# The PEER layer's queries, choice of experts and experts in one block, with another order of the picks

## The diff under test

Both blocks become one, without a barrier between. Beside the queries VectorE picks the keys of the first tile alone; the scores of the three other tiles are kept. The experts work in steps of two slots (`GROUP = 2`) with a software pipeline from step to step (a step's weights are made at the start of the next step), and a timetable puts the picks (`late`) and choices of later tiles in pieces between these steps. 12 slots have room in place of 16; the first four are free beside the queries, and the gathers into the others wait for the last scores. GpSimd reads the ids where they lie, without a copy. All loops of this layer are unrolled.

```diff
 HP = 2 * PH
 SLOTS = PH * TOPK
-ROWS = 16
-GROUP = 4
-
-def peer(m, o_ch):
-    nc = m.nc
-    with ExitStack() as c:
-        sb = lambda n, s, d=F32: c.enter_context(nc.sbuf_tensor(n, s, d))
-        h_tok = sb("peer_h_tok", [P, TT, D])
-        choice = Choice(m, c)
-        cross_out_peer_in(m, o_ch, h_tok, choice)
-        m.clear_signals()
-        peer_experts(m, h_tok, choice)
-
+ROWS = 12
+SOON = 4
+GROUP = 2
 PART = PH // 2
 PARTS = TT * 2
-EARLY = TT - 1
+PER_PART = PART * TOPK
+ROUNDS = TT * SLOTS // GROUP
+GROUPS_TILE = SLOTS // GROUP
+CHOICE_STEPS, LATE_STEPS = 8, 4
...
+        self.late_i = m.at(30.75, "peer_late_i", [P, LATE, TOPK], U32)
+        self.late = m.at(32, "peer_late", [P, TT - 1, HP, KEYS])
...
+def timetable():
+
+    work = [("choice", 1)]
+    for t in range(1, TT):
+        work += [("late", t, 0), ("late", t, 1), ("choice", 2 * t), ("late", t, 2), ("late", t, 3), ("choice", 2 * t + 1)]
+    turns, h = [], 0
+    for n, item in enumerate(work):
+        while h < 4 + 9 * n:
+            turns.append(None)
+            h += 1
+        turns.append(item)
+        h += CHOICE_STEPS if item[0] == "choice" else LATE_STEPS
+    return turns + [None] * (ROUNDS + 3 - h)
...
+        h_tok = m.at(0, "peer_h_tok", [P, TT, D])
...
+        sc = m.at(56, "peer_sc", [P, RING, KEYS])
+        sc2 = m.at(58, "peer_sc2", [P, 2, KEYS])
+        top_i = m.at(59, "peer_top_i", [P, 2, TOPK], U32)
+        keys = m.at(60, "peer_keys", [P, HP, KEYS])
+        q = m.at(68, "peer_q", [P, RING, SEQ])
+        gain = m.at(76, "peer_gain", [P, D])
+        first_scratch = [m.at(76 + 4 * n, f"peer_scratch{n}", [P, PART * TOPK * TOPK]) for n in range(3)]
+        rms = RootMean(m, c, "peer_norm", 89.5, 2)
         out = PlainOut(m, c, "xa_out", DT, o_ch, None, h, lambda k: m.col("norm_ffn", k), rms, h_tok)
+        experts = Experts(m, c, h_tok, choice)
...
+        all_units = u0 + HP
+        ORDER = []
+        for x in range(HP + 1):
+            ORDER += [("q", x)] if x < HP else []
+            ORDER += [("s", x - 1)] if x >= 1 else []
+        turns = timetable()
...
         def _(pool):
             pool.iota(choice.count[:, :], [[1, TOPK]], base=0, channel_multiplier=0,
                       allow_small_or_imprecise_dtypes=True).then_inc(choice.count_made, 1)
             split_weights(m, pool, DT + HP)
+            for j in range(TT * SLOTS):
+                if j == SOON:
+                    pool.wait_ge(scores_done, HP)
...
+            for what, x in ORDER:
+                s = x % RING
+                if what == "q":
+                    pe.wait_ge(m.w_split, u0 + x + 1)
+                    if x >= RING:
+                        pe.wait_ge(q_copied, x - RING + 1)
+                    column(m, pe, s, h, m.banks[LOWER + s][:, :], out.turn.ready if x == 0 else None).then_inc(m.w_used, 1)
+                else:
+                    pe.wait_ge(q_copied, x + 1)
+                    if x >= RING:
+                        pe.wait_ge(scores_read, x - RING + 1)
+                    for t in range(TT):
+                        mm = pe.matmul(m.banks[UPPER + s][:, t * KEYS:(t + 1) * KEYS], q[:, s, t * P:(t + 1) * P],
+                                       keys[:, x, :], start=True, stop=True)
+                    mm.then_inc(scores_done, 1)
+            pe.wait_ge(scores_read, HP)
+            for step_no in range(ROUNDS + 3):
+                experts.tensor(pe)
...
+                if (what, x) == ("s", HP // 2 + 3):
+                    choice.scalar(act, 0)
+            for item in turns:
+                if item is None:
+                    experts.scalar(act)
+                elif item[0] == "late":
+                    for n in range(LATE_STEPS):
+                        experts.scalar(act)
+                else:
+                    for n in range(4):
+                        experts.scalar(act)
+                    choice.scalar(act, item[1])
+                    for n in range(CHOICE_STEPS - 4):
+                        experts.scalar(act)
...
+            alone = lambda: None
+            for p in range(HP // 2):
+                s = (2 * p) % RING
+                dve.wait_ge(scores_read, 2 * p + 2)
+                best_16(dve, step, 2, lambda r: sc[:, s + r, :], lambda r: sc2[:, r, :],
+                        lambda r: choice.top_v[:, 0, 2 * p + r, :], lambda r: top_i[:, r, :], alone)
+                dve.sem_inc(sc_free, 2)
+                step(dve.tensor_copy(choice.top_f[:, 0, 2 * p:2 * p + 2, :], top_i[:, :, :]))
+                if p == HP // 4 - 1:
+                    choice.vector(dve, step, 0, [x[:, :] for x in first_scratch], alone)
             choice.vector_gates(dve, step, 0)
+            dve.wait_ge(m.w_split, all_units)
+            between = lambda: experts.vector(dve, step)
+            for item in turns:
+                if item is None:
+                    between()
+                elif item[0] == "late":
+                    choice.vector_late(dve, step, item[1], item[2], scratch[1][:, 0:LATE * KEYS], between)
+                else:
+                    choice.vector(dve, step, item[1], scratch, between)
+                    choice.vector_gates(dve, step, item[1])
...
+class Experts:
...
+        places = [90 + 8 * n for n in range(10)] + [60, 68]
+        self.rows = [m.at(kb, f"peer_row{n}", [P, 2 * D]) for n, kb in enumerate(places)]
+        self.diag = m.at(170, "peer_diag", [P, 2 * GROUP, P])
...
+    def gpsimd(self, pool, j):
+        t, slot = divmod(j, SLOTS)
+        if slot % PER_PART == 0:
+            pool.wait_ge(self.choice.ids_ready, 2 * t + slot // PER_PART + 1)
+        if j >= ROWS:
+            pool.wait_ge(self.row_used, j - ROWS + 1)
+        pool.indirect_dma_start(self.rows[j % ROWS][:, :], None, self.m.ins["peer_uv"],
+                                bass.IndirectOffsetOnAxis(ap=self.choice.ids[:, t, slot:slot + 1], axis=0))\
+            .then_inc(self.loaded[j % ROWS], 16)
+
+    def vector(self, dve, step):
+        h = self.dve_at
+        self.dve_at += 1
+        if h >= GROUPS_TILE + 1 and h % GROUPS_TILE == 1:
+            self.vector_sum(dve, step, h // GROUPS_TILE - 1)
+        if h >= GROUPS_TILE + 2 and h % GROUPS_TILE == 2:
+            self.vector_last(dve, h // GROUPS_TILE - 1)
+        if 1 <= h <= ROUNDS:
+            g = h - 1
+            t, first = divmod(g * GROUP, SLOTS)
+            dve.wait_ge(self.acts_ready, g + 1)
+            dve.tensor_tensor(self.weight[:, g % 4, :], self.acts[:, g % 4, :],
+                              self.choice.gates[:, t, first:first + GROUP], ALU.mult).then_inc(self.weight_ready, 1)
+        if h < ROUNDS:
+            for r in range(GROUP):
+                j = h * GROUP + r
+                s = j % ROWS
+                dve.wait_ge(self.loaded[s], 16 * (j // ROWS + 1))
+                dot = dve.tensor_tensor_reduce(self.rows[s][:, 0:D], self.rows[s][:, 0:D], self.h_tok[:, j // SLOTS, :],
+                                               1.0, 0.0, ALU.mult, ALU.add, self.dots[:, h % 4, r:r + 1])
+            dot.then_inc(self.dots_ready, 1)
...
+    def scalar(self, act):
+        h = self.act_at
+        self.act_at += 1
+        if 1 <= h <= ROUNDS:
+            g = h - 1
+            act.wait_ge(self.weight_ready, g + 1)
+            for r in range(GROUP):
+                j = g * GROUP + r
+                if j >= 2 * GROUP:
+                    act.wait_ge(self.row_used, j - 2 * GROUP + 1)
+                act.activation(self.diag[:, j % (2 * GROUP), :], self.m.ident[:, :], ACT.Copy,
+                               scale=self.weight[:, g % 4, r:r + 1]).then_inc(self.diag_ready, 1)
+        if h < ROUNDS:
+            act.wait_ge(self.dots_ready, h + 1)
+            act.activation(self.acts[:, h % 4, :], self.dots[:, h % 4, :], ACT.Gelu).then_inc(self.acts_ready, 1)
...
+    def tensor(self, pe):
+        h = self.pe_at
+        self.pe_at += 1
+        if not 1 <= h <= ROUNDS:
+            return
+        for r in range(GROUP):
+            j = (h - 1) * GROUP + r
+            t, slot = divmod(j, SLOTS)
+            pe.wait_ge(self.diag_ready, j + 1)
+            for half in range(2):
+                mm = pe.matmul(self.m.banks[2 * t + half][:, :], self.diag[:, j % (2 * GROUP), :],
+                               self.rows[j % ROWS][:, D + half * 512:D + (half + 1) * 512],
+                               start=(slot == 0), stop=(slot == SLOTS - 1), skip_group_check=True)
+            mm.then_inc(self.row_used, 1)
...
```

More of the change, by code:

```diff
@@ L2480, in __init__ @@
     def __init__(self, m, c):
-        nc = m.nc
         self.m = m
-        sb = lambda n, s, d=F32: c.enter_context(nc.sbuf_tensor(n, s, d))
         sem = lambda n: m.sem(c, n)
[L2485 to L2498, removed]
+        self.gates = m.at(16, "peer_gates", [P, TT, SLOTS])
+        self.ids = m.at(18, "peer_ids", [P, TT, SLOTS], U32)
+        self.top_v = m.at(20, "peer_top_v", [P, TT, HP, TOPK])
```

(108 more changed lines are left out.)

152 lines of the change are left out of this document (12 added, 140 removed).

## The computation

```python
def peer_ffn(h, wq, sub_keys, u_table, v_table):
    q = (hf @ wq).reshape(t, PEER_HEADS, 2, PEER_HALF)
    sc = jnp.einsum('thpd,hpnd->thpn', q, sub_keys).astype(jnp.float32)
    top_v, top_i = lax.top_k(sc, PEER_TOPK)
    cand = (top_v[:, :, 0, :, None] + top_v[:, :, 1, None, :]).reshape(t, PEER_HEADS, kk)
    cand_id = (top_i[:, :, 0, :, None] * PEER_N_KEYS + top_i[:, :, 1, None, :]).reshape(t, PEER_HEADS, kk)
    best_v, best_pos = lax.top_k(cand, PEER_TOPK)
    expert_id = jnp.take_along_axis(cand_id, best_pos, axis=-1)
    gate = jax.nn.softmax(best_v, axis=-1)
    ...
        u = jnp.take(u_table, eb, axis=0)
        act = jax.nn.gelu(jnp.einsum('phkd,pd->phk', u, xb).astype(jnp.float32), approximate=False)
        wgt = (gb * act).astype(v_table.dtype)
        return jnp.einsum('phk,phkd->pd', wgt, jnp.take(v_table, eb, axis=0))
```

## Baseline

| what | before |
|---|---|
| device time, median of 3 | 2969.45 us |
| the profiled execution: its time, its span | 2968.68 us, 2967.0 us |
| busy share of the span: PE, DVE, POOL, ACT | 82%, 54%, 51%, 22% |
| gathers of expert rows (software_dynamic) | 73728 packets, 536.90 MB |
| first and last gather issued by POOL | 1658.4 and 2918.8 us |
| chain that ended last: gathers, PE bank L2844 | 22%, 7% of the span |

### Its profile

One profiled execution on the slowest core, in us unless ns is written; L12 is line 12 of the kernel. 1 busy time (PEld: TensorE's weight loads), 2 busy tenths in 40 slices (PEclk: granted clock), 3 DMA queues, 4 the chain that ended last, 5 costly groups with the idle time before them and its releaser, 6 DMA issues. The chain is left out here.

```text
span 2967.0 us, 30627 instructions
## 1 busy us (share of the span) xinstructions
PE 2428.2 (82%) x9128; PEld 1594.9 (54%) x9128; DVE 1591.2 (54%) x3290; ACT 641.4 (22%) x1623; POOL 1526.7 (51%) x1089
## 2 busy tenths in 40 slices
PE   8999689997899979598799477776868687777776
PEld 6887567786778649487478233332323233333332
DVE  1266793325324558630228575757575665657554
ACT  2111333215321310222322111212111121112111
POOL 6776546680467530466266445454545454554552
PEclk9999889997899979799899689898989898898999
DMA  3332002230122200023121699999999999999997
GB/s 132 92 93 84 1 1 78 78 100 8 51 79 91 71 1 1 8 93 119 43 94 57 263 421 422 422 422 417 422 422 422 421 404 422 422 422 412 422 422 299
DMA packets 103710, 641.78 MB, mean 216 GB/s; under 512 B 12608, under 2 KB 12992, under 8 KB 37952
## 3 DMA queue, kind: packets, MB, share of 16 engines
q0 software_dynamic: 73728, 536.90, 43.6%
q1 hardware_dynamic: 29888, 103.72, 11.2%
HBM read 638.48 MB, written 2.10 MB: 216 GB/s over the span
## 5 line engine op out<-in xcount | busy, mean ns | idle before, releaser
L2844 PE MATMUL bank<-peer_rows,peer_diag 128*128 128x512 f32 x2048 | 977.5, 637 | 314.4 <-ACT peer_diag L2821 309.8
L2844 PEld LDWEIGHTS bank<-peer_rows,peer_diag 128*128 128x128 f32 x2048 | 408.9, 204 | 883.7 <-issue 494.2
L2782 DVE CUSTOM_DVE_ANT_0 peer_rows<-peer_rows,peer_h_tok 128x1024 f32<-128x1024 f32 x512 | 620.5, 1225 | 443.1 <-DMA peer_rows<-in_peer_uv,peer_at 429.8
L2767 POOL DMA_INDIRECT peer_rows<-in_peer_uv,peer_at x512 | 608.2, 1188 | 287.7 <-issue 112.3
L206 POOL TENSOR_TENSOR w_parts<-ring,zero 128x1024 fp32r<-128x1024 f32 x164 | 310.8, 1895 | 337.9 <-PE bank L283 129.4
L209 POOL TENSOR_TENSOR w_parts<-ring,w_parts 128x1024 fp32r<-128x1024 f32 x164 | 399.0, 2433 | 30.0 <-POOL w_parts L206 30.0
L2814 ACT ACTIVATE peer_acts<-peer_dots 128x4 f32<-128x4 f32 x128 | 26.3, 205 | 934.6 <-DVE peer_dots L2782 934.6
L2757 POOL COPY peer_at<-peer_ids 128x4 uint32 x128 | 39.4, 308 | 328.3 <-PE bank L2844 327.1
L2821 ACT ACTIVATE peer_diag<-ident,peer_weight 128x128 f32<-128x128 f32 x512 | 163.9, 390 | 46.7 <-DVE peer_weight L2787 45.0
L259 PE MATMUL bank<-ssm_h_high,w_parts 128*128 128x512 f32 x512 | 158.1, 390 | 0.8 <-DVEq L642 0.8
L259 PEld LDWEIGHTS bank<-ssm_h_high,w_parts 128*128 128x128 f32 x512 | 96.2, 188 | 21.0 <-DVEq L642 1.0
(11 more groups left out here) (557 smaller groups left out, 3798.1 us busy)
## 6 DMA issues: line engine op xcount, KB each, us to landing
ring<-in_weights SPq DMA_DIRECT2D x180, 512.0 KB, 3.5
peer_rows<-in_peer_uv,peer_at POOLq DMA_INDIRECT x512
resid<-in_x SPq DMA_DIRECT2D x1, 2048.0 KB
out<-resid SPq DMA_DIRECT2D x4, 512.0 KB, 7.7
xa_mem<-in_mem SPq DMA_DIRECT2D x1, 1024.0 KB, 4.9
peer_keys<-in_peer_keys SPq DMA_DIRECT2D x1, 1024.0 KB
ssm_o_gain<-in_rows SPq DMA_DIRECT2D x1, 512.0 KB, 3.3
att_o_gain<-in_rows SPq DMA_DIRECT2D x1, 512.0 KB
```

The costliest lines, as they stand in the source:

```text
L2767: pool.indirect_dma_start(rows[:, s, :], None, ins["peer_uv"], bass.IndirectOffsetOnAxis(ap=at[:, g, r:r + 1], axis=0))\
L2782: dot = dve.tensor_tensor_reduce(rows[:, s, 0:D], rows[:, s, 0:D], h_tok[:, t, :], 1.0, 0.0, ALU.mult, ALU.add, dots[:, g, r:r + 1])
L2844: mm = pe.matmul(m.banks[2 * t + half][:, :], diag[:, s % (2 * GROUP), :], rows[:, s, D + half * 512:D + (half + 1) * 512], start=False, s ...
```

## Timing with the edit

The kernel now needs 1.3% less time.

| what | before | after |
|---|---|---|
| device time, median | 2969.14 us (4 runs) | 2928.82 us (4 runs, 2926.51 to 2930.47) |
| ratio, 95% interval | | 0.9866 (0.9849 to 0.9883) |
| the profiled execution: its span | 2967.0 us | 2927.0 us |
| last weight split begins | 1623.9 us | 1614.3 us |
| first gather issued | 1658.4 us | 1616.9 us |

The change takes 40 us away, 1.3%. The profile is told by three points in time. The first gather goes out 41.5 us earlier. The last dot product, which waits for the last gather, comes 35.7 us earlier, so the stream of gathers takes 1295.7 us in place of 1289.9, 5.8 us more. From the last dot to the end it is 14.4 us in place of 18.7, 4.3 us less. 41.5 - 5.8 + 4.3 = 40.0 us.

The account below looks back on a forecast made before the run. The prediction took the experts to be bound by their gathers through the DMA engines. Its sum was 2969.5 - 33 (start) - 3 (tail) + 2 (holes and code fetches) = 2935 us, between 2923 and 2952.

Parts of the forecast that it names:

- The bound: Experts' stage: gathers bind at 420 GB/s, 512 slots taking 1272 us; only their start, holes and the tail count.
- The start: Ahead of the experts: first gathers go out right behind GpSimd's last weight split, about 1625 instead of 1658.4 us; gain 33 us.
- The first choice: Beside the queries: choosing the first half tile's ids takes some 24 us, so they are ready about 1612 us.
- The steady state: Expert steps with a choice: VectorE needs 42 us against 40 us of DMA over eight steps; twelve slots absorb the deficit.
- The feared running dry: Gather stream: twelve slots and unrolled code starve it, 3% less throughput, 38 us more, 2972 us; slower by over 0.2%: 0.06.
- The allowance of 2 us for holes and code fetches in the stream: Gather stream: 2 us added for extra holes and instruction fetches of the unrolled code.
- The tail: Behind the last gather: shrinks by 3 us, as the last group has two slots, not four.

## Looking back

### Why the prediction was right, and where it missed

**The main cause.** The experts' 512 gathers, 1 MB each, keep the DMA engines full at 421 GB/s, so the kernel ends when the stream that was started ends. After the change the first gather goes out 41.5 us earlier (1616.9 us in place of 1658.4), and the time falls by 40 us. Three runs on the new kernel split this up. Making the first gather wait for VectorE's picks again, with three tiles picked beside the queries, took 2960.0 us; the same kernel without that wait took 2937.5, so letting the gathers go ahead of the picks is worth 22.6 us. Picking only the first tile instead of three there is worth 8.7 us more (2928.8). And TensorE's needless wait ahead of the first query column is worth 11.7 us by the medians (2940.5 us with the wait put back), 7.8 us by the traces. The medians add up to 43 us against 40.3 measured. Counted in the traces from the last transposes ahead of the queries, the three are worth 23.1, 7.7 and 7.8 us, and with 1.5 us of unchanged code that make the 40 us of the profiled executions. The rest of the change adds next to nothing by itself: with the gathers held behind three tiles' picks, as before, the first one went out 11.3 us earlier than before, and 10.8 us of that were there when the first query column was copied out; the stream was 4.7 us longer and the tail 4.2 us shorter. The single block is worth something because it lets the gathers go ahead of the picks.

**The bound: right.** The prediction said that only the start of the gathers, gaps and the tail behind the last one count, as VectorE has slack in the stream. When the first gather was held back by 32.2 us (1614.9 to 1647.1), the span rose by 23.9 us; the stream became 8.3 us shorter, of which some 7 us are the stand-still that the earlier-starting kernel had and this one has not. From first gather to last dot the stream took 1295.7 us after, 1295.7 with the wait at the queries put back, and 1294.6 with the gathers held: it does not depend on when it starts.

**The start: right in its mechanism, too small by 8 us.** The prediction let the first gather follow the last weight split at about 1625 us, and it does follow it within 0.2 us, but at 1616.9. With TensorE's wait put back it went out at 1626.4, where the old times had the split's end. The step that failed is the one that took the query columns to run at their old times (last split over at 1626.4 us). TensorE waited 5.2 us ahead of the first column for a signal that ScalarE gave only behind a norm, and after that idle time its granted clock was 0.50, the lower of its two levels (1.2 GHz), from 1530 to 1535 us, where it is 1.00 in the same stretch after; the first column took 8.2 us from first matmul to copy in place of 5.8. The new code has no such wait. The diff shows it, and the row of the trace (idle 5.17 us, ended by ScalarE's L2653) was there before the change. The remaining 1.5 us lay in code that was not changed.

**The first choice: right.** 24 us were reckoned for it; it ran from 1585.6 to 1608.4 us, and was done 8 us ahead of the end of the last split, so it held nothing up.

**The steady state: right in its outcome, wrong in its sum.** A cut-up choice was said to need 42 us of VectorE in 40 us of transfers, a deficit borne by 12 slots. The prediction's own terms, sixteen dots at 1.3 us, seven wide operations at 1.2 and some twenty narrow ones at 0.4 to 0.5, add up to 37 to 39 us, not 42. The first one took 40.7 us (1643.2 to 1683.9), with VectorE busy for 37.5 of them and waiting for gathers in between, and the DMA share was 1.01: there was no deficit to bear. With each pick and choice done in one piece the time rose to 2952.5 us. The feared running dry is thus real, and it is the cutting up that keeps it away.

**The allowance of 2 us for holes and code fetches in the stream: too small.** The stream grew by 5.8 us, although its gaps are gone. The growth sits at the end: one of 16 DMA engines finishes 13 us behind the others, before some 4 us. Instruction fetches, which the prediction named, are not shown to be the reason: with TensorE's experts in a loop, and 13 of 16 of its code packets gone from the stream, the time was 2929.7 us and the engine just as late. With ScalarE's code made longer by 15 packets, a second engine was late as well and the time did not move clearly (2931.6 us). The Trainium skill, page "DMA: Bandwidth & Descriptors", section "Latency and other measured facts", says that two of the 16 engines, 7 and 15, are usually slower than the rest in traces, and guesses at the descriptor rings of the transfers that GpSimd issues; by its account this would be a property of the engine and not of the code. The traces agree in part: an engine is late with TensorE's fetches and without them, but it is one and not two (a share of 0.06), and they do not name it, so the cause stays open. The same page of the Trainium skill, section "Why a DMA increments its semaphore by 16 and not by 1", says that a transfer counts as landed only when every engine has added its one; the dots that go on at 2.47 us each while 15 engines are idle agree with that. A reading that fits, and that no run was made to test, is that gaps let the late engine catch up, so that they cost less than they seem to. With the choices in one piece the stream lost 36 us of transfers in its gaps and grew by 25.3 us only, and its tail was some 2 us long instead of 13. Before the change there were gaps, and a tail of 4 us.

**The tail: right in sign.** 3 us were reckoned for a last group of two slots instead of four; it is 4.3 us, 14.4 us from the last dot to the end in place of 18.7.

**The sum.** Predicted -33 (start), -3 (tail), +2 (stream), 2935 us. Measured by the trace -41.5, -4.3, +5.8, and 2928.8 us by the runs. The error of 6 us is 8.5 us of the start, most of it at the head of the queries, and 1.3 us of the tail, less 3.8 us in the stream.

### What to carry to other kernels

When a stage is bound by a stream of transfers at the full rate, look for what stands ahead of its first transfer, and let the transfers go before the work that only their consumers need; what they land in must be free by then, and four slots were enough to bridge the wait for the other eight. Long work of the consuming engine is then cut to pieces that fit between its steps: with 12 slots of 2.5 us, a piece of 20 us in one lump cost 3.4 us each on average (23.7 us over seven, with the smaller picks in one piece as well). And a signal that buffers are free at the start should be given ahead of everything, or not be waited for: one placed behind a norm cost 8 to 12 us here.

### What the runs showed of the hardware

The mean DMA share hides a single late engine. At 1.01 and 421 GB/s all 16 look alike; only behind the stream, as 13 us at 0.06 to 0.07, does it show that one was behind by about five gathers of 2.5 us. Kernels whose first gather goes out at 1614.9, 1616.9, 1626.4 and 1647.1 us, and whose stream has no gap later on, all end with such a tail of 12 to 13 us. The kernel with undivided choices, whose stream ran dry several times, has one of some 2 us.

Code is fetched by the same DMA engines: 16 packets of 16 KB, one every 80 us, vanished from the stream but for 3 when TensorE's 512 slots became a loop, and 1920 instructions more on ScalarE, into which 3840 waits had been put two by two, brought 15 packets of 8 KB, which is 64 bytes for each. In neither direction did this move the time beyond the spread of the runs, with transfers at the full rate beside it.
